# Pairwise square sums, token-column norms and moved waits in a two-layer hybrid backbone on one core

## The chip, the cores and the metric

One NeuronCore of one Trainium2 chip (trn2) runs the kernel. The time is device microseconds of one execution, and the runs of the kernel before give 1271.9 us as their median.

## The reference, cut to what matters

Two layers work on 256 latent tokens (`x`) and 256 context tokens (`ctx`) of 1024 channels, in float32. Each layer normalises and modulates the stream, multiplies it by a combined input matrix, runs a gated convolution and windowed attention beside each other, normalises both, multiplies by an output matrix and adds the gated result. Then it normalises and modulates again and runs a SwiGLU (layer 0) or a top-2-of-8 expert SwiGLU (layer 1). Layer 1 leaves out the context's output.

```python
def rmsnorm(x, g):
    xf = x.astype(jnp.float32)
    y = xf * lax.rsqrt(jnp.mean(xf * xf, axis=-1, keepdims=True) + EPS)
    return (y * g.astype(jnp.float32)).astype(x.dtype)
def modulate(x, shift, scale):
    return x * (1 + scale) + shift
...
    sh1, sc1, g1, sh2, sc2, g2 = jnp.split(sc @ w_ada[layer] + b_ada[layer], 6, axis=-1)
    xn = modulate(rmsnorm(h, norm1_g[layer]), sh1, sc1)
    ...
    y = merge_groups(y_conv, y_attn, g_conv, g_attn, w_out[layer])
    h = h + g1 * y
    xn2 = modulate(rmsnorm(h, norm2_g[layer]), sh2, sc2)
    h = h + g2 * channel_mixer(layer, xn2, ...)
```

## The kernel before, in words

**Layout.** The residual stream `h` lies with channels on the 128 partitions: eight blocks (k = 0 to 7) of 512 columns, latent tokens first, context tokens behind them. Layer 1's second norm covers the latent 256 alone. Every engine has its program written out by hand, and semaphores order them.

**Products.** A weight matrix comes in chunks of 1 MB through two slots. SyncE's queue loads a chunk (`load`, L284) when VectorE has done with the slot's former one. ScalarE rounds it to its high part (`split_hi`, L276), VectorE subtracts for the low part (`split_lo`, L282), and TensorE multiplies high by high, high by low and low by high (L309 to L311), in `gemm_chunk` or, where the right-hand side is only just being made, in `gemm_first` (L324). The output product of a layer has four chunks of 256 output channels (j = 0 to 3). Behind each, VectorE adds the gated result to `h` (L1928) and raises `h_mixed`.

**The norms.** There are four, keyed (layer, norm); (0, 0) has a way of its own and stays. For the three later ones ScalarE squares each block of `h` (`norm_sq`, L542) into two alternating buffers. TensorE multiplies each square by a matrix of ones into one PSUM bank (`norm_pe`, L581), so that each partition holds the sum for each token. ScalarE takes the root of that (`root_act`, L562) and VectorE the reciprocal (`root_dve`, L587), both 512 (or 256) columns wide. Then, in units of 256 tokens, VectorE multiplies `h` by gain and reciprocal root (L602), ScalarE adds the shift to form the high part `xh` (L574), and VectorE forms the low part `xl` (L607), which `gemm_first` waits for.

**Around the norm (0, 1).** In the output product of layer 0, the order on ScalarE for each j is: high part of the next chunk, then the squares of the two blocks that the chunk before made. On VectorE it is: low part of the next chunk, wait for chunk j, update `h`. TensorE sums the two squares behind chunk j. Behind the last of the squares it multiplies eight strips of layer 1's modulation weights (`layer_1_strips`, L434, 64 records) and begins the up product. GpSimd's queue (POOL) issues the loads of these strips, 1 MB each, in one go when the merged attention output is complete (L2005).

**Around the norm (1, 0).** At the end of the second down product VectorE updates `h` block by block (L1981), sixteen instructions of 256 columns. ScalarE squares, TensorE sums the eight squares, then waits for all of `h` and adds up the remaining modulation groups (`mod_rows`, L452: eight products, sixteen records, into bank `SUM_BANK`), then begins layer 1's input product.

**Around the norm (1, 1).** In the output product of layer 1, ScalarE for j = 3 does the high part of the first expert chunk (`m_hi`, L1217), then squares blocks 4 and 5, then the high part of the second expert chunk. VectorE does the low part of the first expert chunk (`m_lo`, L1224) and the eight diagonals for g2 (L1939) between its updates of `h` for j = 2 and j = 3. TensorE sums the squares, transposes `h` in two halves (`residual_pe`, L1055), multiplies the g2 diagonals (L1060) and goes on to the route of the experts (L1025, L1046). The experts' weights come through a ring of six slots, which is loaded ahead from the output product on.

```python
            for k in range(k0, k1):
                pe.wait_ge(sem("sq"), KT * q + k + 1)
                pe.matmul(ps[:, norm_bank(key), 0:w], ones, tmp[:, k % 2, 0:w], start=k == 0,
                          stop=k == KT - 1).then_inc(sem("sq_used"), 1)
```

Of the kernel before, what the change touches and what calls it, by code (L numbers as in the profile page):

```python
# [122 lines left out]
def hybrid_backbone(nc, x, c, ctx, c_ctx, w_ada, b_ada, norm1_g, norm2_g, w_in, conv_w, q_norm_g, k_norm_g,  # L123
# [5 lines left out]
    with ExitStack() as stack:  # L129
# [63 lines left out]
        z_strips, _ = at("z_strips", Z, [P, 4, 2 * D])  # L193
        ada0 = [at("ada0_a", ZONE, [P, 4, 2 * D])[0], at("ada0_b", A, [P, 4, 2 * D])[0]]
# [197 lines left out]
        SUM_BANK, COL_BANK = 5, 6  # L392
# [41 lines left out]
        def layer_1_strips(pe):  # L434
            pe.wait_ge(sem("strip_l1"), 16 * KT)
            for k in range(KT):
                for b in range(4):
# [14 lines left out]
        def mod_rows(pe, phase):  # L452
            pe.wait_ge(sem("ada_used"), ada_base[phase + 1])
            n = 2 * len(sums(phase))
            for v, (s, gi) in enumerate(sums(phase)):
                for half in range(2):
# [73 lines left out]

        def norm_sq(act, key, k0=0, k1=KT):
            q, w = 2 * key[0] + key[1], norm_w[key]
            for k in range(k0, k1):
# [6 lines left out]
                if k >= 2:  # L540
                    act.wait_ge(sem("sq_used"), KT * q + k - 1)
                act.activation(tmp[:, k % 2, 0:w], h[:, k, 0:w], ACT.Square).then_inc(sem("sq"), 1)  # L542
# [16 lines left out]
        def root_act(act, key):  # L559
            q, w = 2 * key[0] + key[1], norm_w[key]  # L560
            act.wait_ge(sem("sq_used"), KT * (q + 1))
# [15 lines left out]
        def norm_pe(pe, key, k0=0, k1=KT):  # L577
            q, w = 2 * key[0] + key[1], norm_w[key]
            for k in range(k0, k1):
                pe.wait_ge(sem("sq"), KT * q + k + 1)  # L580
                pe.matmul(ps[:, norm_bank(key), 0:w], ones, tmp[:, k % 2, 0:w], start=k == 0,  # L581
                          stop=k == KT - 1).then_inc(sem("sq_used"), 1)

        def root_dve(dve, key):
            q, w = 2 * key[0] + key[1], norm_w[key]
            dve.wait_ge(sem("std"), q + 1)
            dve.reciprocal(rstd[:, 0, 0:w], std[:, 0, 0:w]).then_inc(sem("rstd"), 1)  # L587

        def norm_dve(dve, key):
# [4 lines left out]
            dve.wait_ge(sem("rstd"), q + 1)  # L594
            dve.wait_ge(sem("gain_out"), mods_at[key])
            units = KT * w // SEQ
            for u in range(units + 2):
                if u < units:
                    k, s = norm_unit(key, u)
                    if u >= 4:  # L600
                        dve.wait_ge(sem("xh" if key == (1, 1) else "xl"), 2 * KT * q + u - 3)
                    dve.scalar_tensor_tensor(tmp4[:, u % 4, :], h[:, k, span(s)], gain[:, layer, norm, s, k:k + 1],  # L602
                                             rstd[:, 0, span(s)], ALU.mult, ALU.mult).then_inc(sem("tn"), 1)
# [453 lines left out]

# [620 lines left out]
        def _(pe):  # L1678
# [21 lines left out]
            for layer in range(DEPTH):  # L1700
# [19 lines left out]
                for j in range(OUT_CH):  # L1720
# [6 lines left out]
                    if j >= 1:  # L1727
                        norm_pe(pe, (layer, 1), 2 * j - 2, 2 * j)
                norm_pe(pe, (layer, 1), KT - 2, KT)
                if layer == 0:  # L1730
                    layer_1_strips(pe)
# [43 lines left out]
                    norm_pe(pe, (1, 0))  # L1775
                    pe.wait_ge(sem("h_ffn"), 2 * KT)
# [10 lines left out]
        def _(act):  # L1787
# [33 lines left out]
            for layer in range(DEPTH):  # L1821
# [17 lines left out]
                for j in range(OUT_CH):  # L1839
                    if j < OUT_CH - 1 or layer == 0:  # L1840
# [3 lines left out]
                    if j >= 1:  # L1844
# [200 lines left out]
```

## Time and profile before

| what | us |
|---|---|
| median of 3 runs | 1271.9 |
| lowest and highest of them | 1271.89, 1274.14 |
| the profiled execution | 1272.6 |
| its span in the profile | 1270.8 |
| TensorE (PE) busy | 1191.4 (94%) |
| VectorE (DVE) busy | 819.0 (64%) |
| ScalarE (ACT) busy | 582.5 (46%) |

PE is the matrix engine and PEld its weight loads, DVE is VectorE, ACT ScalarE, POOL GpSimd, SP SyncE; a q behind a name is that engine's queue of transfers. Times in the rows are microseconds from the start of the span. A float32 matmul is two records in the trace, a transpose is one. A record's length holds a tail that overlaps the next record, so the start of one to the start of the next is its cost in a row. Brackets at the end of a timeline row hold the idle time ahead of it and what ended that.

### The profile page before, as it was taken

To read this page: it belongs to the slowest core of one execution; us is meant where nothing else is said; L and a number is where in the kernel's file an instruction comes from. 1 tells how busy PE (TensorE), PEld (TensorE's weight loads), DVE (VectorE), ACT (ScalarE), POOL (GpSimd) and SP (SyncE) were. 2 spreads that over 40 slices of the span, in tenths; PEclk is the share of its full clock that TensorE was granted. 3 is DMA by queue.
4 is the path that set the end of the run, shared out by engine and by line. 5 is a ranking of instruction groups with operands and counts; after the bars stand their busy time and mean duration, and the time that the engine had idled before them with its cause. 6 is when DMAs were issued, how large, how long until landed. Compare 5 with 4: busy or idle time off the path is not lost.

```text
span 1270.8 us, 15491 instructions
## 1 busy us (share of the span) xinstructions
PE 1191.4 (94%) x5992; PEld 949.3 (75%) x5992; DVE 819.0 (64%) x954; ACT 582.5 (46%) x627; POOL 32.0 (3%) x64
## 2 busy tenths in 40 slices
PE   4899989799999999999997997889999999999996
PEld 2576655575888888888875875878888888888884
DVE  2736368727455544232236678578888988989895
ACT  3423247615222211222225446457676766767751
POOL 0000000100100000000000000000000000000000
PEclk8899999899999999999999999889999999999998
DMA  9764610281655453223232340449989989989970
GB/s 370 274 226 155 232 34 2 88 309 62 236 177 210 173 201 99 79 87 100 99 99 67 100 133 2 170 171 354 346 325 341 366 317 343 368 311 345 366 275 35
DMA packets 95687, 255.70 MB, mean 201 GB/s; under 512 B 6350, under 2 KB 55686, under 8 KB 91526
## 3 DMA queue, kind: packets, MB, share of 16 engines
q1 hardware_dynamic: 86224, 212.77, 46.6%
q0 software_dynamic: 8064, 41.95, 8.7%
q8 instruction: 40, 0.66, 0.2%
q10 hardware_dynamic: 1334, 0.13, 0.1%
q14 instruction: 25, 0.20, 0.1%
HBM read 253.77 MB, written 1.05 MB: 201 GB/s over the span
## 4 chain that ended last, share of the span: by engine, by line
PE 83%; DVE 10%; ACT 3%; issue 1%; DMA 1%; ACTq 0%; DVEq 0%
PE ps L309 24%; PE ps L311 24%; PE ps L310 24%; PE ps L1240 1%; PE ps L738 1%; DMA router<-in_moe_router_dram 1%; PE ps L581 1%; PE ps L420 1%; DVE tmp L602 1%; DVE wl L282 1%; PE ps L771 1%; PE ps L755 1%; DVE xl L607 1%; DVE mwl L1224 1%; DVE mx L821 1%
## 5 line engine op out<-in xcount | busy, mean ns | idle before, releaser
L1224 DVE TENSOR_TENSOR mwl<-mraw,mwh 128x2816 fp32r<-128x2816 f32 (+1 forms) x96 | 294.5, 3088 | 33.0 <-ACT mwh L1217 32.9
L309 PE MATMUL ps<-xh,wh 128*128 128x512 f32 (+1 forms) x768 | 287.3, 374 | 19.3 <-DVE xl L607 7.9
L310 PE MATMUL ps<-xl,wh 128*128 128x512 f32 (+1 forms) x768 | 281.3, 366 | 0.0
L311 PE MATMUL ps<-xh,wl 128*128 128x512 f32 (+1 forms) x768 | 281.2, 366 | 0.0
L1217 ACT ACTIVATE mwh<-mraw 128x2816 fp32r<-128x2816 f32 (+1 forms) x96 | 245.9, 2561 | 71.7 <-PE ps L311 71.7
L282 DVE TENSOR_TENSOR wl<-raw,wh 128x2048 fp32r<-128x2048 f32 x59 | 135.1, 2290 | 186.7 <-ACT wh L276 186.5
L309 PEld LDWEIGHTS ps<-xh,wh 128*128 128x128 f32 x768 | 147.3, 192 | 56.1 <-issue 17.2
L276 ACT ACTIVATE wh<-raw 128x2048 fp32r<-128x2048 f32 x59 | 112.5, 1908 | 114.9 <-PE ps L311 95.5
L311 PEld LDWEIGHTS ps<-xh,wl 128*128 128x128 f32 x768 | 147.1, 192 | 23.3
L310 PEld LDWEIGHTS ps<-xl,wh 128*128 128x128 f32 x768 | 147.4, 192 | 22.7 <-issue 0.7
L309 PE MATMUL ps<-mwh,xg_h 128*128 128x512 f32 (+1 forms) x384 | 144.8, 377 | 1.6 <-DVE hg L1467 1.6
L311 PE MATMUL ps<-mwh,xg_l 128*128 128x512 f32 (+1 forms) x384 | 144.0, 375 | 0.0
L310 PE MATMUL ps<-mwl,xg_h 128*128 128x512 f32 (+1 forms) x384 | 143.6, 374 | 0.0
L309 PEld LDWEIGHTS ps<-mwh,xg_h 128*128 128x128 f32 x384 | 72.2, 188 | 13.7 <-issue 1.9
L310 PEld LDWEIGHTS ps<-mwl,xg_h 128*128 128x128 f32 x384 | 72.1, 188 | 11.6
L311 PEld LDWEIGHTS ps<-mwh,xg_l 128*128 128x128 f32 x384 | 72.0, 187 | 10.5
L309 PE MATMUL ps<-mwh,ht_h 128*128 128x512 f32 x176 | 70.1, 398 | 4.0 <-DVE mwl L1224 4.0
L1828 ACT ACTIVATE z<-ps 128x1024 f32<-128x1024 f32 (+1 forms) x18 | 15.0, 833 | 119.2 <-PE ps L311 119.2
L310 PE MATMUL ps<-mwl,ht_h 128*128 128x512 f32 x176 | 69.6, 395 | 0.0
L311 PE MATMUL ps<-mwh,ht_l 128*128 128x512 f32 x176 | 69.6, 395 | 0.0
L309 PE MATMUL ps<-hid_h,wh 128*128 128x512 f32 x176 | 68.5, 389 | 0.0
L310 PE MATMUL ps<-hid_l,wh 128*128 128x512 f32 x176 | 68.5, 389 | 0.0
(237 smaller groups left out, 1388.5 us busy)
## 6 DMA issues: line engine op xcount, KB each, us to landing
mraw<-in_moe_w_dram SPq DMA_DIRECT2D x128, 704.0 KB, 6.4
raw<-in_ffn_w_dram SPq DMA_DIRECT2D x33, 1024.0 KB, 5.3
mraw<-in_moe_w_dram SPq DMA_DIRECT2D x24, 1024.0 KB, 6.4
mraw<-in_moe_w_dram SPq DMA_DIRECT2D x40, 512.0 KB, 7.6
strip_w<-in_w_ada_dram POOLq DMA_DIRECT2D x19, 1024.0 KB, 6.9
raw<-in_w_in_dram SPq DMA_DIRECT2D x18, 1024.0 KB, 5.5
ada<-in_w_ada_dram POOLq DMA_DIRECT2D x32, 512.0 KB, 5.3
raw<-in_w_out_dram SPq DMA_DIRECT2D x8, 1024.0 KB, 5.3
```

The source lines that it names most:

```text
L276: act.activation(wh[:, s, :], raw[:, s, :], ACT.Copy).then_inc(sem("hi_done"), 1)
L282: dve.tensor_tensor(wl[:, s, :], raw[:, s, :], wh[:, s, :], ALU.subtract).then_inc(sem("lo_done"), 1)
L309: pe.matmul(out_ap, lh, rh, start=first, stop=False)
L310: pe.matmul(out_ap, lh, rl, start=False, stop=False)
L311: return pe.matmul(out_ap, ll, rh, start=False, stop=last)
L420: last = pe.matmul(ps[32 * b:32 * b + 32, STRIP_BANK, :], cs_wide[:, k, :], strip_w[:, t % 3, b * 512:(b + 1) * 512], start=k == 0, stop=k ...
L581: pe.matmul(ps[:, norm_bank(key), 0:w], ones, tmp[:, k % 2, 0:w], start=k == 0, stop=k == KT - 1).then_inc(sem("sq_used"), 1)
L602: dve.scalar_tensor_tensor(tmp4[:, u % 4, :], h[:, k, span(s)], gain[:, layer, norm, s, k:k + 1], rstd[:, 0, span(s)], ALU.mult, ALU.mult) ...
L607: dve.scalar_tensor_tensor(xl[:, k, span(s)], tmp4[:, (u - 2) % 4, :], modc(layer, s, 3 * norm + SH1, k), xh[:, k, span(s)], ALU.add, ALU. ...
L1217: act.activation(mwh[:, c % 3, 0:n], mraw[:, m_slot(c), 0:n], ACT.Copy).then_inc(sem("mhi"), 1)
L1224: dve.tensor_tensor(mwl[:, m_slot(c), 0:n], mraw[:, m_slot(c), 0:n], mwh[:, c % 3, 0:n], ALU.subtract).then_inc(sem("mlo"), 1)
L1828: act.activation(z[:, 2 * col:2 * col + 2, 0:w], ps[:, b:b + 2, 0:w], ACT.Copy).then_inc(sem(f"z{layer}"), 1)
```

## The change

1. **Pair sums.** VectorE adds the two squares of a pair (`norm_add`) and raises `sq_used`; the third and fourth add of each norm also wait for an earlier sum of TensorE (`sq_sum`). For (1, 0) there are eight square buffers (`sq8`), and the add stands between the updates of `h`.
2. **Token columns.** TensorE takes a block of 128 tokens of the pair sum as the weights and one column of ones as the moving side, so that the sum of each token stands in one column with the tokens on the partitions. Root and reciprocal work on 4 (or 2) columns. VectorE multiplies the identity by each column, and TensorE multiplies ones by these diagonals into bank 7 (`norm_spread`). VectorE's normalisation reads that bank.
3. **Places.** The last pair sum and the spread of (0, 1) stand inside the strips, ahead of the fifth and of the seventh. The sums and the spread of (1, 0) stand inside `mod_rows`, ahead of its third and fourth group; `mod_rows` starts when block 4 of `h` is done, in bank 4 instead of 5. The last pair sum of (1, 1) stands between the two halves of transposes, its spread behind them, ahead of g2.
4. **Squares ahead of parts.** In both output products ScalarE does the squares ahead of the high part of the next chunk, in layer 1 also ahead of the first expert conversion. VectorE does the pair's add ahead of the low part.
5. **Strips held back.** The loads of strips 4 and 5 wait for chunk 0 of the output product, those of 6 and 7 for chunk 1.

```diff
-        SUM_BANK, COL_BANK = 5, 6
+        SUM_BANK, COL_BANK = 4, 6
...
+        def layer_1_strips(pe, last_sum, spread):
             for k in range(KT):
+                pe.wait_ge(sem("strip_l1"), 16 * KT)
+                if k == 4:
+                    last_sum()
+                if k == 6:
+                    spread()
...
             for v, (s, gi) in enumerate(sums(phase)):
+                if v == 2:
+                    for p in range(KT // 2):
+                        norm_pe(pe, (1, 0), p)
+                if v == 3:
+                    pe.wait_ge(sem("h_ffn"), 2 * KT)
+                    norm_spread(pe, (1, 0))
...
+        def pair_sum(key, p):
+            if key == (1, 0):
+                return sq8[:, 2 * p, :]
+            return (std, rstd)[p % 2][:, 1, 0:norm_w[key]]
+
+        def norm_add(dve, key, p):
+            q = 2 * key[0] + key[1]
+            dve.wait_ge(sem("sq"), KT * q + 2 * p + 2)
+            if p >= 2:
+                dve.wait_ge(sem("sq_sum"), KT // 2 * (q - 1) + p - 1)
+            dve.tensor_tensor(pair_sum(key, p), square_of(key, 2 * p), square_of(key, 2 * p + 1), ALU.add).then_inc(
+                sem("sq_used"), 1)
...
-        def norm_pe(pe, key, k0=0, k1=KT):
+        def norm_pe(pe, key, p):
             q, w = 2 * key[0] + key[1], norm_w[key]
+            pe.wait_ge(sem("sq_used"), added(q, p + 1))
+            for b in range(w // P):
+                last = pe.matmul(ps[:, norm_bank(key), b:b + 1], pair_sum(key, p)[:, b * P:(b + 1) * P], ones[:, 0:1],
+                                 start=p == 0 and b == 0, stop=p == KT // 2 - 1 and b == w // P - 1,
+                                 skip_group_check=True)
+            last.then_inc(sem("sq_sum"), 1)
+
+        def norm_spread(pe, key):
+            q, w = 2 * key[0] + key[1], norm_w[key]
+            for b in range(w // P):
+                pe.wait_ge(sem("rstd"), rstd_count(q) + b + 2)
+                last = pe.matmul(ps[:, NORM_BANK, b * P:(b + 1) * P], ones, rstd[:, 0, b * P:(b + 1) * P], start=True,
+                                 stop=True)
+            last.then_inc(sem("spread"), 1)
...
+            nb = w // P
+            dve.reciprocal(std[:, 0, 8:8 + nb], std[:, 0, 0:nb]).then_inc(sem("rstd"), 1)
+            dve.wait_ge(sem("rstd"), rstd_count(q) + 1)
+            for b in range(nb):
+                dve.tensor_scalar(rstd[:, 0, b * P:(b + 1) * P], ident, std[:, 0, 8 + b:9 + b], None, ALU.mult).then_inc(
+                    sem("rstd"), 1)
...
                 last.then_inc(sem("h_ps"), 1)
-
+                if b == 0:
+                    norm_pe(pe, (1, 1), OUT_CH - 1)
+            norm_spread(pe, (1, 1))
...
                     if j >= 1:
-                        norm_pe(pe, (layer, 1), 2 * j - 2, 2 * j)
-                norm_pe(pe, (layer, 1), KT - 2, KT)
+                        norm_pe(pe, (layer, 1), j - 1)
                 if layer == 0:
-                    layer_1_strips(pe)
+                    layer_1_strips(pe, lambda: norm_pe(pe, (0, 1), OUT_CH - 1), lambda: norm_spread(pe, (0, 1)))
...
-                    norm_pe(pe, (1, 0))
-                    pe.wait_ge(sem("h_ffn"), 2 * KT)
+                    pe.wait_ge(sem("h_ffn"), KT + SUM_BANK + 1)
                     mod_rows(pe, 4)
...
                 for j in range(OUT_CH):
+                    if j >= 1:
+                        norm_sq(act, (layer, 1), 2 * j - 2, 2 * j)
                     if j < OUT_CH - 1 or layer == 0:
                         split_hi(act, n + j + 1)
                     if layer and j == OUT_CH - 1:
                         m_hi(act, 0, 0, 0, 0)
-                    if j >= 1:
-                        norm_sq(act, (layer, 1), 2 * j - 2, 2 * j)
...
                 for j in range(OUT_CH):
+                    if j >= 1:
+                        norm_add(dve, (layer, 1), j - 1)
                     if j < OUT_CH - 1 or layer == 0:
                         split_lo(dve, n + j + 1)
...
+                norm_add(dve, (layer, 1), OUT_CH - 1)
                 norm_dve(dve, (layer, 1))
...
                             last.then_inc(sem("h_ffn"), 1)
+                            if part and m >= 2 and m % 2 == 0:
+                                norm_add(dve, (1, 0), m // 2 - 1)
+                    norm_add(dve, (1, 0), KT // 2 - 1)
...
             for k in range(KT):
+                if k >= 4:
+                    pool.wait_ge(sem("gemm_done"), first_chunk[0, "out"] + (k - 2) // 2)
                 layer_1_load(pool, k)
```

## Rows read from the trace of the kernel before

**Rows 1.** The page: the chain that ended last, by engine.

```profile
PE 83%; DVE 10%; ACT 3%; issue 1%; DMA 1%; ACTq 0%; DVEq 0%
```

**Rows 2.** Timeline before layer 0's chunk 3: start, length, engine, line, operation, idle before.

```profile
272.45 1.91 ACT L276 ACTIVATE wh<-raw 128x2048 fp32r<-128x2048 f32 x1 [19.36 <-DMA raw<-in_w_out_dram]
...
274.94 1.98 PE L581 MATMUL ps<-tmp,const 128*128 128x512 f32 x4 [1.38 <-ACT tmp L542]
276.91 0.47 PE L309 MATMUL ps<-xh,wh 128*128 128x512 f32 x1
```

**Rows 3.** DMA: issue of strips; issues to landing; queues' packets from 256 to 258.

```profile
245.54 2.08 POOL L431 DMA_DIRECT2D z_strips<-in_w_ada_dram  x4 [102.88 <-DVE xl L996]
...
strip_w<-in_w_ada_dram POOLq DMA_DIRECT2D x3, 1024.0 KB, 18.1
raw<-in_w_out_dram SPq DMA_DIRECT2D x1, 1024.0 KB, 24.4
...
q0 software_dynamic: 89, 0.72, 86.0%
q1 hardware_dynamic: 90, 0.09, 13.2%
```

**Rows 4.** Timeline behind layer 0's chunk 3, up to the normalisation.

```profile
287.91 1.88 PE L581 MATMUL ps<-tmp,const 128*128 128x512 f32 x4
292.40 3.64 PE L438 MATMUL ps<-z_strips,cs_wide 128*32 128x512 f32 x32
...
292.51 0.69 ACT L562 ACTIVATE std<-ps,const 128x512 f32<-128x512 f32 x1 [1.55 <-PE ps L581]
...
293.23 3.35 DVE L587 RECIPROCAL rstd<-std 128x512 f32<-128x512 f32 x1 [3.46 <-ACT std L562]
296.62 1.27 DVE L602 SCALAR_TENSOR_TENSOR tmp<-h,gain,rstd 128x256 f32<-128x256 f32 x3
```

**Rows 5.** Timeline of the end of layer 1's output product: ACT, DVE, PE.

```profile
814.97 2.56 ACT L1217 ACTIVATE mwh<-mraw 128x2816 fp32r<-128x2816 f32 x1
...
819.00 0.88 DVE L1928 SCALAR_TENSOR_TENSOR h<-ps,mod,h 128x256 f32<-128x256 f32 x2 [2.24 <-PE ps L311]
819.79 3.08 DVE L1224 TENSOR_TENSOR mwl<-mraw,mwh 128x2816 fp32r<-128x2816 f32 x1
...
825.61 0.88 DVE L1928 SCALAR_TENSOR_TENSOR h<-ps,mod,h 128x256 f32<-128x256 f32 x2 [1.16 <-PE ps L311]
...
830.45 1.67 DVE L602 SCALAR_TENSOR_TENSOR tmp<-h,gain,rstd 128x256 f32<-128x256 f32 x4
...
827.96 1.91 PE L1055 MATMUL ps<-const,h 128*128 128x128 f32 x16
829.70 1.95 PE L1060 MATMUL ps<-ada,const 128*128 128x128 f32 x16
```

**Rows 6.** Prices: products with eight columns (timeline); an add of two squares, ns min/median/max.

```profile
835.52 0.61 PE L1029 MATMUL ps<-const,lg_part 128*128 128x8 f32 x4 [0.18 <-DVE lg_part L1096]
...
L549 DVE TENSOR_TENSOR sq_sum<-sq_sum,sq x6: 691/693/694, 25.7 to 29.7; 128x512 f32<-128x512 f32 x6
```

**Rows 7.** A gap and the stretch behind it: busy PE, PEld, DVE, ACT, POOL, granted clock, DMA.

```profile
690.96 0.39 PE L309 MATMUL ps<-xh,wh 128*128 128x256 f32 x1 [3.06 <-DVE wl L282]
...
690.96:696.00 5.04, 5.04 (x29) 5.04 (x30) 2.22 (x1) 0.00 (x0) 0.00 (x0) 0.66 0.79 251
```

**Rows 8.** Timeline between the last down product and layer 1's first normalisation.

```profile
657.73 6.36 DVE L1981 SCALAR_TENSOR_TENSOR h<-ps,mod,h 128x256 f32<-128x256 f32 x16 [1.75 <-PE ps L311]
...
669.81 7.03 PE L458 MATMUL ps<-acc,const 128*8 128x512 f32 x16
...
674.12 1.28 DVE L602 SCALAR_TENSOR_TENSOR tmp<-h,gain,rstd 128x256 f32<-128x256 f32 x3
```

**Rows 9.** The transposes of the first stage by tile: ns min/median/max, first and last start.

```profile
L1683 PE MATMUL ps<-const,xin x32: 272/421/448, 9.8 to 16.1; 128*128 128x128 f32 x32
```

More of the change, by code:

```diff
@@ L193, in hybrid_backbone @@
         z_strips, _ = at("z_strips", Z, [P, 4, 2 * D])
+        sq8, _ = at("sq8", ZONE, [P, KT, TOK])
         ada0 = [at("ada0_a", ZONE, [P, 4, 2 * D])[0], at("ada0_b", A, [P, 4, 2 * D])[0]]
@@ L529, in norm_bank, with added, rstd_count, rstd_of @@
             return 0 if key == (1, 0) else NORM_BANK
+        def added(q, p):
+            return KT + KT // 2 * (q - 1) + p
+        def rstd_count(q):
+            return (0, 1, 2 + NBLK, 3 + 2 * NBLK)[q]
+        def rstd_of(key, s):
+            return rstd[:, 0, span(s)] if key == (0, 0) else ps[:, NORM_BANK, span(s)]
+        def square_of(key, k):
+            return sq8[:, k, 0:norm_w[key]] if key == (1, 0) else tmp[:, k % 2, 0:norm_w[key]]
+        def pair_sum(key, p):
[9 more added lines that the diff above has]
+                sem("sq_used"), 1)
         def norm_sq(act, key, k0=0, k1=KT):
@@ L539, in norm_sq @@
                     continue
-                if k >= 2:
-                    act.wait_ge(sem("sq_used"), KT * q + k - 1)
-                act.activation(tmp[:, k % 2, 0:w], h[:, k, 0:w], ACT.Square).then_inc(sem("sq"), 1)
+                if k >= 2 and key != (1, 0):
+                    act.wait_ge(sem("sq_used"), added(q, k // 2))
+                act.activation(square_of(key, k), h[:, k, 0:w], ACT.Square).then_inc(sem("sq"), 1)
         def first_sum(dve):
@@ L560, in root_act @@
             q, w = 2 * key[0] + key[1], norm_w[key]
-            act.wait_ge(sem("sq_used"), KT * (q + 1))
+            if key == (0, 0):
+                act.wait_ge(sem("sq_used"), KT)
+            else:
+                act.wait_ge(sem("sq_sum"), KT // 2 * q)
+                w = w // P
             act.activation(std[:, 0, 0:w], ps[:, norm_bank(key), 0:w], ACT.Sqrt, bias=eps, scale=1.0 / D).then_inc(
@@ L586, in root_dve @@
             dve.wait_ge(sem("std"), q + 1)
-            dve.reciprocal(rstd[:, 0, 0:w], std[:, 0, 0:w]).then_inc(sem("rstd"), 1)
+            if key == (0, 0):
+                dve.reciprocal(rstd[:, 0, :], std[:, 0, :]).then_inc(sem("rstd"), 1)
+                return
+            nb = w // P
[4 more added lines that the diff above has]
+                    sem("rstd"), 1)
         def norm_dve(dve, key):
@@ L593, in norm_dve @@
                 root_dve(dve, key)
-            dve.wait_ge(sem("rstd"), q + 1)
+            if key == (0, 0):
+                dve.wait_ge(sem("rstd"), 1)
+            else:
+                dve.wait_ge(sem("spread"), q)
             dve.wait_ge(sem("gain_out"), mods_at[key])
@@ L602, in norm_dve @@
                     dve.scalar_tensor_tensor(tmp4[:, u % 4, :], h[:, k, span(s)], gain[:, layer, norm, s, k:k + 1],
-                                             rstd[:, 0, span(s)], ALU.mult, ALU.mult).then_inc(sem("tn"), 1)
+                                             rstd_of(key, s), ALU.mult, ALU.mult).then_inc(sem("tn"), 1)
                 if u >= 2 and key != (1, 1):
```

6 lines of the change are left out of this document (removed).

## The prediction

> **What bounds it now.** I read the chain of waits first: TensorE holds 83% of it and VectorE 10% [rows 1]. So time is to be had only where TensorE waits, or where it does work that can go. The change touches three such places, the ends of the stages in front of three norms. I read each in the timelines, engine by engine, and the DMA view beside them. Call the four parts of an output product chunks 0 to 3.
>
> In layer 0, chunk 3's weights (w_out) reach ScalarE at 272.45. TensorE has waited 1.38 us for squares that stand behind their conversion and begins chunk 3 at 276.91 [rows 2]. The transfer took 24.4 us, beside eight 1 MB strips issued from 245.54 on [rows 3]. After chunk 3 come sums, strips, a 3.35 us reciprocal, and the normalisation starts at 296.62 [rows 4]. In layer 1 the same end runs from 819.0 to 830.45, with the first expert conversion in its midst [rows 5].
>
> **The prices.** A pair of squares now costs TensorE two 512-column sums, four records of about 0.43 us (1.7 us; half for 256 tokens) [rows 4]. It becomes a VectorE add (0.69 us for 512 columns, some 0.42 for 256 by the same rate) and four (two) products of 128x128 weights with one column. No row has one column; the nearest has eight: four records, two products, in 0.61 us, 0.26 of it the tail [rows 6], so 0.23 a product, 0.9 us a pair. The loaded weights set that, so I take it; bounds are 0 and the old 1.7 us. The reciprocal of 512 columns (3.35 us) becomes one of four (under 0.2), four 128x128 diagonals (0.2 each: eight fill the time between 822.8 and 824.45, 1.16 ahead of 825.61 [rows 5]) and four 128-column products of two records each (0.9 us; sixteen such records took 1.95 us [rows 5]). The root falls from 0.69 us [rows 4], I allow 0.3. The move of the sum bank costs nothing of itself; what it permits is in stretch B.
>
> **Stretch A, layer 0.** Counting back from 274.94 [rows 2], chunk 2 ends at 273.56, began about 262.5 and chunk 1 ended at 260.8, chunk 0 near 249.9. The change takes 0.8 us off the sums after chunk 1. Does w_out come sooner? Strips 4 and 5 are now issued at 249.9, 6 and 7 at 260.8. While both queues hold work they alternate packet by packet: 89 packets and 0.72 MB against 90 packets and 0.09 MB in two us [rows 3]. So w_out's share depends on whether a strip is in flight, not on how many. Strip 5 landed at 266.2 (the second of the middle three, issued 248.1, 18.1 us [rows 3]). Strips 6 and 7, issued at 260.8, are in the queue well before strip 5 has drained. It never runs dry, and w_out lands at 272.45 as before. The other queues have room: behind the waiting strips POOL holds only the ada loads, which wait for the strips' products anyway; the strips themselves land near 272 again and are needed after chunk 3, at 289; SP's next load (ffn) is issued some 3 us later, since VectorE's split for chunk 2 now stands behind squares and an add, and it queues behind w_out as before. Splitting w_out takes 4.3 us: chunk 3 starts at 276.8, at most 0.15 us earlier. But TensorE is done with chunk 2 and its cheap sums at 273.5: its idle time grows from 1.4 to 3.3 us. After an idle gap of 3.06 us the granted clock averaged 0.66 over the next 5.0 us [rows 7]: 3.4 us at 1.2 instead of 2.4 GHz, 1.7 us lost. I take that price here; the other end is none, as after 1.38 us.
>
> Behind chunk 3 (time T, 287.91 before): a pair sum 0.9, strips 0 to 3 3.4; h, squares and add are ready at T+3.8, so the last sum ends at T+5.3; strips 4 and 5 to T+7.0, root, reciprocal and diagonals beside them to T+6.9; the spread ends at T+7.9, and the normalisation starts at T+8.1 in place of T+8.7 (296.62 less 287.91 [rows 4]). Its units are paced by VectorE either way; reading the factor from PSUM costs what the h update pays for its PSUM operand, 0.40 a unit (sixteen in 6.36 us [rows 8]), no more than now. A gives 0.15+0.6 = 0.75 us, less 1.7: **+0.95 us**.
>
> **Stretch B, into layer 1.** Sixteen h updates run 657.73 to 664.1; the eight 512-column sums end at 669.8, the modulation sums take 7.0 us, the normalisation starts at 674.12 [rows 8]. Now four modulation sums come first. They wait for h part 4; VectorE, with one add inside, has it at 662.4, no later than TensorE's own end (662.3) by more than 0.1. Pair 0 is summed at 666.8. Here is a new wait: the third add stands ahead of h part 7 on VectorE and waits for that sum, though it overwrites nothing. So part 7 ends at 668.4, its square at 669.1, the last add at 669.8, the last pair sum at 670.8; root, reciprocal and diagonals lie under modulation sums 4 and 5 (to 672.5), the spread ends at 673.45, the normalisation starts at 673.6. **-0.5 us**; from -1.5 (that wait short) to +1.7 (a half-clock stretch in a row of one-column products).
>
> **Stretch C, layer 1's output.** Chunk 2 ends at 818.8, 0.2 ahead of its h update [rows 5]; a chunk is 5.75 us. With two pair sums of 0.45 for 0.86 it ends at 818.4, chunk 3 at 824.6 instead of 825.4. The weight splits now stand behind squares: chunk 2's VectorE part, 2.29 us, is done near 812.2 and its product starts at 812.65, so that still holds, with 0.4 us to spare. What doesn't hold is the first expert conversion. Before, ScalarE did it at 814.97, in idle time, and VectorE's part followed the h update at 819.79 (3.08 us), then the diagonals (1.65 us), with 1.16 us left before the last update at 825.61 [rows 5]. Now ScalarE has squares 4 and 5 ahead of it, which wait for h at 819.5: squares (0.7, less than the 0.88 of the h updates) to 820.2, conversion (2.56) to 822.8, VectorE's part to 825.9, diagonals to 827.6, the add to 828.0, and only then the last h update, to 828.9 instead of 826.5: 2.4 us late. TensorE idles 824.6 to 828.0, 3.4 us but for one small sum to 828.9.
>
> At full clock: eight transposes (sixteen in 1.9) to 829.9, last pair sum 830.6, second transposes 831.6, spread 832.1, normalisation 832.25 against 830.45 (+1.8); g2's sixteen records now follow to 834.0, where before they ended at 831.65, and the route's transposes stand behind them: late by 2.35. At half clock up to the spread: 830.65, 831.55, 833.3, 834.2; normalisation 834.3; g2 at full clock ends at 836.05: +4.4. The gap being longer than the 3.06 us one, I take **+4.4 us**, with 2.35 as the lower end. The experts' ring is full by then in both kernels, so a late route moves everything behind it.
>
> **Sum.** +0.95 -0.5 +4.4 = +4.85 us on the profiled execution's 1272.6 (its span is 1270.8, the rest lies around it and doesn't change), 1277.4. That execution lies 0.7 above the median of the runs, 1271.9; the difference carries over, so **1276.7**.
>
> **Rivals.**
> - **The clock holds somewhere.** It falls in C alone: -0.75-0.5+4.4, 1275.0 (0.12). In A alone: 0.95-0.5+2.35, 1274.7 (0.06). In neither: 1.1 us, 1273.0 (0.08). For it: the clock stayed full after 1.38 us, and small sums stand in both gaps; against: the 3.06 us gap [rows 7].
> - **w_out early, ends not slower.** Its place is the hold before strips 6 and 7. If these come after strip 5 has drained, w_out has the engines alone and its remaining third is done in about 1 us. From a landing before 269.2 on (273.5 less 4.3) chunk 3 follows without a gap: A is -0.75-3.3, no lost clock. The sum is -4.05-0.5+4.4 = -0.15, 1271.7; with C at full clock 1269.7. For it: only 4 to 6 MB of strips, not 8, are then ahead; against: strip 6 is issued 5.4 us before strip 5 lands, and the alternation doesn't depend on the number queued. Together 0.12.
> - **The expert conversion holds nobody.** Then C has h at 825.5, the normalisation 3.4 us later at 828.9: -1.5. The sum is -1.05, 1270.8 (0.06); with w_out early too, -6.05, 1265.8 (0.04). Against it: program order on VectorE.
> - **Transposes don't lift the clock.** If they leave it at 1.2 GHz until the route is through, g2 takes 3.4 and the thirty-two records after it 6.8 us (at 0.21 each): from 834.2 to 844.4, against 831.65 and 3.7 us, 835.35; +9.05, in all 1281.4 (0.06). The thirty-two transposes of the first stage went from 421 ns (median) to 272 within one unbroken run [rows 9], 272 being what they take at full clock: transposes do lift it. The Trainium skill, TensorE: Matmul & The Clock Gate, Part 4: PE-mode transpose, says the full clock doesn't engage for transposes, which don't count as busy in the same way; the trace disagrees, so this stays small.
>
> **How the numbers follow.** My case has 0.46. Faster or slower by 0.2%, 2.5 us, is about what a measurement of this kernel can tell from no change. Slower: my case, C's stretch alone, half of A's alone, the transposes, 0.66 after rounding. Faster: both gains together and some of the early w_out and of the free conversion, 0.12. The rest, 0.22, is same. The range 1270.6 to 1279.8 leaves out the two ends (0.10) and the fringes of mine and of the early w_out.
>
> **What would show it.** In the changed profile: w_out issued near 248 and landing after 24 us; over 3 us idle ahead of chunk 3 and a granted clock under 1 behind it; pair sums of 0.9 us; normalisation 8.1 us after chunk 3. In layer 1, ScalarE's first expert conversion behind squares 4 and 5, VectorE's update of the last chunk waiting for nothing but its own queue, 2 to 3 us late, the clock at half in the transposes. I am wrong if w_out lands before 269, if the last update follows chunk 3 directly, or if one-column products cost well over 0.23 us.

## The result and the profile after

The changed kernel takes 1278.8 us (median of 5 runs, 1278.6 to 1281.1) against 1271.9 (5 runs) for the kernel before: ratio 1.0057, interval 1.0045 to 1.0069. The forecast was 1276.7 within 1270.6 to 1279.8, slower at 0.66. The profiled execution took 1278.8 us, its span is 1276.8 (1270.8 before), its mean granted clock 0.969 (0.976). Line numbers are those of the changed kernel, in experiments 8 and 11 those of the kernel before.

| landmark | before | after | difference |
|---|---|---|---|
| strips issued (GpSimd) | 245.54 | 244.00 | -1.54 |
| layer 0's second norm, normalisation | 296.62 | 297.41 | +0.79 |
| first update of the stream behind the last down product | 657.73 | 660.03 | +2.30 |
| layer 1's first norm, normalisation | 674.12 | 677.98 | +3.86 |
| layer 1's output product, end of chunk 1 | 812.20 | 817.03 | +4.83 |
| layer 1, the route's logits copied (VectorE) | 835.04 | 842.58 | +7.54 |
| end of the span | 1270.8 | 1276.8 | +6.0 |

The differences between neighbouring lines are what each stretch costs: A +2.33, B +1.56, C +2.71, and four pieces that the change doesn't touch: -1.54 ahead of A, +1.51 between A and B, +0.97 between B and C, -1.54 behind C.

**Stretch A.** Timeline of the changed kernel, all engines, then the DMA view of 235 to 300 us (issues, KB, us from issue to landing).

```profile
244.00 2.08 POOL L432 DMA_DIRECT2D z_strips<-in_w_ada_dram  x4 [101.85 <-DVE xl L1057]
...
271.07 1.91 ACT L277 ACTIVATE wh<-raw 128x2048 fp32r<-128x2048 f32 x1 [8.86 <-DMA raw<-in_w_out_dram]
275.52 0.77 PE L310 MATMUL ps<-xh,wh 128*128 128x512 f32 x1 [3.57 <-DVE wl L283]
...
288.93 0.95 PE L621 MATMUL ps<-const,std 128*128 128x1 f32 x8
293.38 1.05 PE L621 MATMUL ps<-const,rstd 128*128 128x1 f32 x8
...
294.76 0.18 DVE L641 RECIPROCAL std<-std 128x4 f32<-128x4 f32 x1 [2.07 <-ACT std L602]
294.98 0.87 DVE L644 TENSOR_SCALAR rstd<-const,std 128x128 f32<-128x128 f32 x4
296.21 1.16 PE L630 MATMUL ps<-rstd,const 128*128 128x128 f32 x8
297.41 1.26 DVE L663 SCALAR_TENSOR_TENSOR tmp<-h,gain,ps 128x256 f32<-128x256 f32 x3 [1.56 <-PE ps L630]
```

```profile
strip_w<-in_w_ada_dram POOLq DMA_DIRECT2D x3, 1024.0 KB, 13.2
...
raw<-in_w_out_dram SPq DMA_DIRECT2D x1, 1024.0 KB, 24.5
```

Read the square brackets first: TensorE idles 3.57 us where it idled 1.38 [rows 2], and what ends it is VectorE's split of chunk 3, which hangs on the transfer. Three of the four held strips are in the first row; they land sooner after their issue (13.2 for 18.1 us [rows 3]); w_out does not. The chain behind chunk 3 is 0.4 us longer than forecast (8.5 us from chunk 3 to the normalisation for 8.1), though the reciprocal is 0.18 us in place of 3.35 [rows 4].

The granted clock of four stretches of the changed kernel, where 1.00 is 2.4 GHz and 0.50 would be 1.2 GHz throughout (length, busy PE, PEld, DVE, ACT, POOL, then the clock, the DMA share and GB/s):

```profile
275.50:281.50 6.00, 5.98 (x16) 4.73 (x17) 3.61 (x6) 2.95 (x3) 0.00 (x0) 0.56 0.56 175
...
314.20:320.20 6.00, 6.00 (x19) 4.79 (x20) 3.56 (x3) 1.69 (x1) 1.05 (x2) 0.72 0.79 269
673.30:676.80 3.50, 3.50 (x6) 0.39 (x5) 1.05 (x5) 0.26 (x1) 0.00 (x0) 0.52 0.01 2
833.40:837.40 4.00, 3.95 (x21) 3.95 (x22) 1.07 (x4) 1.90 (x4) 1.91 (x4) 0.57 1.00 411
```

The first of these answers the gap ahead of chunk 3, the second a gap of 1.82 us ahead of the second up chunk, which was there before too. In the kernel before, the clock was 1.00 in the six microseconds behind both places. A fifth stretch bears on the piece between B and C. The gap of 3.06 us in layer 1's input product is there in both kernels; behind it the clock was 0.66 over 5.04 us before [rows 7], and it is 0.50 over the same length here:

```profile
694.80:699.84 5.04, 5.04 (x24) 5.04 (x25) 2.17 (x1) 0.00 (x0) 0.00 (x0) 0.50 0.79 247
```

**Stretch B.** Timeline of the changed kernel, DVE and PE, between the last down product and layer 1's first normalisation.

```profile
660.03 2.44 DVE L2045 SCALAR_TENSOR_TENSOR h<-ps,mod,h 128x256 f32<-128x256 f32 x6 [1.75 <-PE ps L312]
...
664.71 3.60 PE L469 MATMUL ps<-acc,const 128*8 128x512 f32 x8
...
668.24 2.96 PE L621 MATMUL ps<-const,sq 128*128 128x1 f32 x24
669.40 0.69 DVE L564 TENSOR_TENSOR sq<-sq 128x512 f32<-128x512 f32 x1 [2.57 <-PE ps L621]
...
672.32 1.05 PE L621 MATMUL ps<-const,sq 128*128 128x1 f32 x8 [1.12 <-DVE sq L564]
673.31 3.54 PE L469 MATMUL ps<-acc,const 128*8 128x512 f32 x4
...
676.78 1.16 PE L630 MATMUL ps<-rstd,const 128*128 128x128 f32 x8
...
677.98 1.26 DVE L663 SCALAR_TENSOR_TENSOR tmp<-h,gain,ps 128x256 f32<-128x256 f32 x3 [3.18 <-PE ps L630]
```

The new wait of the third add is there (VectorE idles 2.57 us, TensorE 1.12). The four records of modulation sums that stand between the last token sum and the spread take 3.54 us; at full clock eight of them took 3.60. From the first update to the normalisation it is 17.95 us, before 16.39 [rows 8].

**Stretch C.** Timeline of the end of layer 1's output product in the changed kernel, to be held against [rows 5].

```profile
817.03 0.51 PE L621 MATMUL ps<-const,std 128*128 128x1 f32 x4
...
824.97 4.98 ACT L1280 ACTIVATE mwh<-mraw 128x2816 fp32r<-128x2816 f32 x2
827.61 3.09 DVE L1287 TENSOR_TENSOR mwl<-mraw,mwh 128x2816 fp32r<-128x2816 f32 x1 [3.30 <-ACT mwh L1280]
...
832.52 0.87 DVE L1991 SCALAR_TENSOR_TENSOR h<-ps,mod,h 128x256 f32<-128x256 f32 x2
832.66 0.61 PE L621 MATMUL ps<-const,std 128*128 128x1 f32 x4 [3.07 <-DVE std L564]
833.45 1.78 PE L1116 MATMUL ps<-const,h 128*128 128x128 f32 x8 [0.18 <-DVE h L1991]
...
835.74 1.73 PE L1116 MATMUL ps<-const,h 128*128 128x128 f32 x8
...
837.75 1.95 PE L1123 MATMUL ps<-ada,const 128*128 128x128 f32 x16
837.95 3.22 DVE L663 SCALAR_TENSOR_TENSOR tmp<-h,gain,ps 128x256 f32<-128x256 f32 x8 [1.06 <-PE ps L630]
```

The expert conversion starts 10.0 us later than in [rows 5] (824.97 against 814.97). The whole stretch begins 4.83 us later, so 5.2 us of that are its new place. VectorE waits 3.30 us for it, and the last update of the stream has no idle time ahead of it: it stands in its own queue. Sixteen transposes in two blocks take 3.5 us (1.91 before), almost all of it at half clock. Chunk 3 ends at 829.43: its last record starts at 829.31, one every 0.12 us (832.66 less 3.07 gives 829.59, which holds that record's tail). From there to the normalisation it is 8.52 us; before it was 5.04 (from 825.41).

### The profile page after: what moved, and what is told of

Its sections match the earlier page's. It is cut to its first block, busy times and chain, and to the rows that moved or that the text cites. A ratio compares the mean times of both kernels' runs of the same rounds, so it can differ in the third digit from the quotient of the medians.

```text
span 1276.8 us, 15620 instructions
## 1 busy us (share of the span) xinstructions
PE 1191.7 (93%) x6044; PEld 957.3 (75%) x6044; DVE 820.3 (64%) x976; ACT 581.5 (46%) x627; POOL 31.9 (3%) x64
## 4 chain that ended last, share of the span: by engine, by line
PE 80%; DVE 10%; ACT 4%; DMA 3%; issue 2%; ACTq 0%; DVEq 0%
PE ps L310 23%; PE ps L312 23%; PE ps L311 23%; DMA raw<-in_w_out_dram 2%; DVE wl L283 1%; DMA router<-in_moe_router_dram 1%; PE ps L799 1%; PE ps L1303 1%; PE ps L421 1%; DVE tmp L663 1%; PE ps L816 1%; PE ps L832 1%; DVE mwl L1287 1%; DVE xl L668 1%; ACT mwh L1280 1%
## 5 line engine op out<-in xcount | busy, mean ns | idle before, releaser
L310 PEld LDWEIGHTS ps<-mwh,xg_h 128*128 128x128 f32 x384 | 72.2, 188 | 14.4 <-issue 1.9
L312 PE MATMUL ps<-hid_h,wl 128*128 128x512 f32 x176 | 68.5, 389 | 0.0
```

The lines of the kernel that those rows point to most:

```text
L310: pe.matmul(out_ap, lh, rh, start=first, stop=False)
L312: return pe.matmul(out_ap, ll, rh, start=False, stop=last)
```

## The experiments

Each ratio is against runs of the kernel before on the same chip, with its 95% interval; 0.1% is 1.3 us. The changed kernel's is 1.0057 (1.0045 to 1.0069); where an interval overlaps that one, the gain is no more than an estimate. Unless said otherwise the edit is one to the changed kernel.

**1. No hold of the strips.**

```
-                if k >= 4:
-                    pool.wait_ge(sem("gemm_done"), first_chunk[0, "out"] + (k - 2) // 2)
```

> Strips 4 to 7 of the first FFN are sent as soon as the transfers of w_out are issued, as before the change; all else as in the changed kernel. Theory (the landing of w_out depends on the rate that the strips' transfers take beside it, not on how many of them wait behind the first four, as four strips keep it just as busy as eight): w_out still lands 24 to 25 us after its issue, the third chunk's split starts at the same place and the time is that of the changed kernel within 2 us. Rival (the hold does what it is for): w_out lands 3 us or more later, the third chunk waits longer, and the time rises by 3 us or more. Second rival (the hold costs, because the strips' splits come late): 1 to 2 us faster.

Measured: 1280.7 us, 1.0067 (1.0050 to 1.0084). w_out lands 24.5 us after its issue, exactly as with the hold, and the last chunk's gap and half clock are unchanged. The hold as the change has it doesn't bring w_out sooner, and no cost of it shows within the intervals.

**2. w_out first.** Strips 4 to 7 wait for w_out's last chunk.

```
-                if k >= 4:
-                    pool.wait_ge(sem("gemm_done"), first_chunk[0, "out"] + (k - 2) // 2)
+                if k == 4:
+                    last_out = first_chunk[0, "out"] + OUT_CH - 1
+                    pool.wait_ge(sem(f"raw_in{last_out % 2}"), 16 * (last_out // 2 + 1))
```

> Strips 4 to 7 wait until the last quarter of w_out has landed; all else as in the changed kernel. Theory (w_out shares the DMA engines with strips; with fewer strips beside it the last quarter comes early, the split, the idle 3.57 us of TensorE ahead of the last chunk of layer 0 and the half clock behind it go): last quarter in 13 to 20 us after issue, time 4 to 6 us under the changed kernel, near 1273. Rival (the four strips that are in flight already set the rate): landing still at 22 us or more, and time within 1 us of the changed kernel. Second rival (the strips now come late to the first FFN): w_out early, but the time no lower, with a wait of the first up chunk for a strip's split.

Measured: 1272.8 us, 1.0007 (0.9996 to 1.0017), 6 us under the changed kernel. Timeline (GpSimd, TensorE):

```profile
262.66 1.57 POOL L432 DMA_DIRECT2D strip_w<-in_w_ada_dram  x3 [15.24 <-DMA raw<-in_w_out_dram]
...
284.18 0.95 PE L621 MATMUL ps<-const,std 128*128 128x1 f32 x8
```

The transfer in the DMA view:

```profile
raw<-in_w_out_dram SPq DMA_DIRECT2D x1, 1024.0 KB, 14.5
```

14.5 us in place of 24.5, and from the strips' issue (245.33) to the end of chunk 3 it is 38.85 us, against 44.93. TensorE shows no gap there. The first four strips are still in flight beside w_out here. What decides is when the strips' queue runs empty: beside strips w_out moved 0.10 MB in two microseconds (252 to 254), alone 0.70 MB (260 to 262). In the changed kernel strips are in flight up to some 270 us, and in the kernel before the two queues alternated packet by packet [rows 3]. The Trainium skill, DMA: Bandwidth & Descriptors, Queues, rings and completion order, has a DMA engine take turns among its queues by whole packets; by that rule too a hold helps only if it empties the other queue.

**3. The expert conversion first.**

```
+                    if layer and j == OUT_CH - 1:
+                        m_hi(act, 0, 0, 0, 0)
                     if j >= 1:
                         norm_sq(act, (layer, 1), 2 * j - 2, 2 * j)
                     if j < OUT_CH - 1 or layer == 0:
                         split_hi(act, n + j + 1)
-                    if layer and j == OUT_CH - 1:
-                        m_hi(act, 0, 0, 0, 0)
```

> In layer 1 the first expert conversion is put ahead of the last squares again, on ScalarE; all else as in the changed kernel. Theory (the end of layer 1 is late because VectorE waits for that conversion, 3.30 us, and the tail of the norm stands behind it): the last update of the stream follows the last chunk at once and the squares come no later than the sum needs them; 2.4 to 4.4 us under the changed kernel, near 1275. Rival (the tail is late because of the half clock of the transposes, not because of the order on ScalarE): under 1 us less. Opposite rival (the squares come 2.5 us later behind a conversion that is 4.98 us for two, and the sum waits for them): no faster, or up to 2 us slower.

Measured: 1274.9 us, 1.0023 (1.0011 to 1.0034), 4 us under the changed kernel. Timeline of its end of layer 1 (DVE, PE):

```profile
830.43 0.88 DVE L1991 SCALAR_TENSOR_TENSOR h<-ps,mod,h 128x256 f32<-128x256 f32 x2 [0.42 <-PE ps L312]
...
831.36 1.10 PE L1116 MATMUL ps<-const,h 128*128 128x128 f32 x8 [0.63 <-DVE h L1991]
...
834.81 3.23 DVE L663 SCALAR_TENSOR_TENSOR tmp<-h,gain,ps 128x256 f32<-128x256 f32 x8 [0.61 <-PE ps L630]
```

The last update is again released by TensorE. From the end of chunk 3 (830.23) to the normalisation it is 4.6 us, less than the 5.0 of before, and the transposes run at full clock. The new norm form is sound in C; what cost was the order on ScalarE, with the gap and the half clock that came of it.

**4. The third add waits for no sum** (in B, where it overwrites nothing).

```
-            if p >= 2:
+            if p >= 2 and key != (1, 0):
```

> At the norm behind the first FFN the third pair's add no longer waits for the first pair's token sums (here it overwrites nothing that is still read); all else as in the changed kernel. Theory (the wait of 2.57 us of VectorE delays the sums by 1.12 us and adds to the gap of TensorE): the wait goes, the later column sums start 1 to 2.5 us sooner, 1 to 2.5 us under the changed kernel. Rival (the columns' sums are bound by TensorE's own order: down chunks, sums, 7 us of one-column products): the wait goes and the time stays within 0.5 us. The half clock of the last four one-column products may fall away or move with it, which is worth up to 1.7 us either way.

Measured: 1277.3 us, 1.0039 (1.0027 to 1.0052): 1.5 us less by the medians, 2.3 by the ratios, and the intervals overlap. Timeline (DVE, PE):

```profile
661.89 2.44 DVE L2045 SCALAR_TENSOR_TENSOR h<-ps,mod,h 128x256 f32<-128x256 f32 x6 [1.75 <-PE ps L312]
...
666.57 3.60 PE L469 MATMUL ps<-acc,const 128*8 128x512 f32 x8
670.10 3.73 PE L621 MATMUL ps<-const,sq 128*128 128x1 f32 x32
673.76 2.37 PE L469 MATMUL ps<-acc,const 128*8 128x512 f32 x4
676.06 2.08 PE L630 MATMUL ps<-rstd,const 128*128 128x128 f32 x8
...
678.18 1.26 DVE L663 SCALAR_TENSOR_TENSOR tmp<-h,gain,ps 128x256 f32<-128x256 f32 x3 [2.93 <-PE ps L630]
```

16.3 us from first update to normalisation. That is no price of the wait: experiment 7 has the same edit and takes 18.1 us there, as its token sums fall to half clock too (5.05 us for the 3.73 here). The token sums now follow on without a gap, yet TensorE is slow behind them: the 2.08 us of the spread were 1.16 in the changed kernel. So the half clock in B needs no idle time of TensorE.

**5. The gap of A filled,** and **6. the gap of C filled.** Both with

```
+                    for _ in range(4):
+                        pe.matmul(ps[:, 6, :], ones, const[:, 0:512], start=True, stop=True)
```

in 5 behind the token sums after chunk 2 of layer 0, in 6 behind chunk 3 of layer 1.

> In layer 0, behind the token sums of the norm's second pair, TensorE runs four 512-column fp32 products of ones with a table into a bank that nobody reads; all else as in the changed kernel. They fill its idle time of 3.57 us ahead of the last chunk, and the wait for w_out stays. Theory (part A costs twice: by the gap, and by the half clock that follows it): the last chunk starts within 0.5 us of where it did but at full clock, the stretches at half clock behind it go, and the time is 2 to 3 us under the changed kernel. Rival (the half clock isn't set off by the idle time but is due anyway): it stays, time within 0.5 us.

> In layer 1, behind the last chunk of the attention's output product, TensorE runs the same four products into a bank that nobody reads; all else as in the changed kernel. They fill its wait of 3.07 us for the last pair's add. Theory (the token sums, transposes and spreads behind that wait run at half clock because TensorE had been idle): the eight transposes take 1.1 us for eight in place of 1.7, the tail is 1.3 to 2 us shorter, time 1 to 2 us under the changed kernel, and VectorE's wait of 3.30 us for the expert conversion stays. Rival (the tail hangs on ScalarE and VectorE alone, and TensorE's rate is hidden): transposes fast, time within 0.5 us.

Measured in 5: 1276.2 us, 1.0039 (1.0024 to 1.0053). Timeline (PE), then the clock of the same stretch as above:

```profile
272.04 3.68 PE L1794 MATMUL ps<-const 128*128 128x512 f32 x8
...
275.81 0.47 PE L310 MATMUL ps<-xh,wh 128*128 128x512 f32 x1
```

```profile
275.50:281.50 6.00, 5.91 (x26) 4.74 (x26) 3.60 (x7) 2.96 (x3) 0.00 (x0) 1.00 0.54 175
```

Chunk 3 starts no sooner after the strips' issue (31.6 us, 31.5 in the changed kernel) but at full clock, and ends 2.3 us sooner: some 2.3 of the 6 us that experiment 2 won were clock, the rest the wait.

Measured in 6: 1278.7 us, 1.0061 (1.0046 to 1.0075), no gain. The profile shows what was meant: the transposes take 1.10 and 1.07 us for eight, the clock from 830 to 834 is 1.00, and the tail from chunk 3's end to the normalisation is 7.46 in place of 8.52. VectorE's 3.30 us wait stays. Of stretch C about 1.1 us is clock here; the four runs spread over 5.6 us, more than that. The profiled run is the fastest of them (1274.95 us). In it the gap of 3.05 us in layer 1's input product, at the same moment as in the changed kernel (694.79 for 694.75), is followed by full clock: 1.00 over the 5.04 us in which the changed kernel has 0.50. That is 2.5 us of its lead, and nothing of the filler's.

**7. Edits 2, 3 and 4 together.**

> The changed kernel with three edits together: the later strips wait for w_out's last quarter, the first expert conversion stands ahead of the last squares of layer 1, and the third add of the norm behind the first FFN waits for no sum. Theory (the three losses lie one behind another and add up): the three single runs gave 6.0, 3.9 and 1.5 us under the changed kernel, so 11.4 together, 1267.4, which is 4 to 5 us under the kernel before. Rival (gaps that vanish only move the half clock to other gaps, so that the gains don't add): 1269 to 1272.

Measured: 1264.9 us (6 runs, 1261.5 to 1267.9), 0.9942 (0.9929 to 0.9954): 1.15% under the changed kernel, where the three alone gave 0.50, 0.34 and 0.18, 1.02 in sum. They add up within the intervals, and the kernel is faster than both by a difference that the measurement can tell.

**8. The kernel before, with w_out first,** and **11. that kernel with two filler products** behind the sums of chunk 2 (its expectation calls it the third-last chunk; it is the last but one).

> The kernel before with one edit: strips 4 to 7 wait for the last quarter of w_out. Theory (TensorE's idle 1.38 us ahead of the last chunk is due to w_out's late landing alone): landing 14 to 15 us after its issue in place of 24.4, the wait shrinks to under 0.6 us, and the time falls by 1 to 2 us, near 1270.8. Rival (the 6.0 us that this hold gave in the changed kernel is worth as much here): 5 to 6 us lower, near 1266.5. Second rival (the gap only moves on): within 0.5 us of the kernel before.

> The kernel before with w_out first, and with two 512-column fp32 products that nobody reads behind the sums of the third-last chunk of layer 0: 1.84 us more work on TensorE, where it has no idle time now. It shifts all that follows. Theory (whether the idle 1.78 us ahead of the second up chunk is followed by half clock depends on the moment at which it comes; it came at 311.8 with half clock and in the kernel before at 313.5 without): the half clock there goes, which gives 1.5 us back, so that 1.84 us of work cost 0.3 us or less in the time, and the profile has full clock up to 690 us as in the kernel before. Rival (a shift moves everything and changes no clock): 1.8 us slower than that kernel, near 1274.3, with the half clock of 3.4 us still at the same gap.

Measured: 8 took 1272.5 us, 1.0003 (0.9993 to 1.0012); 11, with more work, 1271.4 us, 0.9990 (0.9980 to 1.0000). In 8 w_out lands in 14.4 us and the 1.38 us idle is gone, but the time isn't. Timeline and clock, 8:

```profile
311.83 0.50 PE L309 MATMUL ps<-xh,wh 128*128 128x512 f32 x1 [1.78 <-DVE wl L282]
```

```profile
311.80:317.80 6.00, 5.97 (x19) 4.80 (x20) 3.60 (x3) 1.72 (x1) 1.06 (x2) 0.72 0.80 274
```

And 11, with the same gap 1.36 us later:

```profile
313.19 0.50 PE L309 MATMUL ps<-xh,wh 128*128 128x512 f32 x1 [1.81 <-DVE wl L282]
```

```profile
313.20:319.20 6.00, 6.00 (x26) 4.98 (x27) 3.56 (x3) 1.68 (x1) 1.06 (x2) 1.00 0.80 271
```

The same idle time of 1.8 us is followed by half clock in one and by full clock in the other. In its profile 8 is 1.65 us ahead of the kernel before at the end of chunk 3 and level with it behind this gap: the gain was given back there. The 1.84 us of filler in 11 cost nothing that shows.

**9, 10 and 12. Other orders in B.** 9 is 7, and 10 is the changed kernel with edit 4, both with sums and spread one modulation row earlier; 12 is 7 with one pair's sums behind each of the first four modulation products.

```
-                if v == 2:
+                if v == 1:
                     for p in range(KT // 2):
                         norm_pe(pe, (1, 0), p)
-                if v == 3:
+                if v == 2:
```

In 12 the loop of `norm_pe` goes out, and behind each product stands instead:

```
+                    if v < 2:
+                        norm_pe(pe, (1, 0), 2 * v + half)
```

> The kernel with the three edits together, and with a fourth: at the norm behind the first FFN all token sums go ahead of the second row of the modulation sums (not the third), and the spread ahead of the third row (not the fourth). Theory (TensorE does two rows, 3.60 us, and then all the sums, 3.73 us, so the last sum ends by its own order and not by the last square): the last sum comes 1.5 us sooner against the first update of that FFN, the normalisation too, and the time falls by another 1.5 us, near 1263.4. Rival (this is covered by other work behind it, or the half clock comes instead): 1265 to 1267.

> The changed kernel with two edits of its part B alone: the third add waits for no sum, and the sums and the spread each go one row of the modulation sums earlier. Theory (part B costs 1.56 us by the order in which TensorE does rows and sums, and by the half clock of the third row in the way of the spread): the normalisation starts 14.5 us after the first update of the stream, against 17.95 in the changed kernel, 16.3 with the first edit alone and 16.4 in the kernel before; time 3 to 3.5 us under the changed kernel, near 1275.5. Rival (a half clock falls on the sums instead): 16 us or more, and at most 1.5 us under the changed kernel.

> The kernel with the three edits together, and at the norm behind the first FFN one pair's eight one-column products (0.95 us) after each of the first four 512-column products of the modulation rows (0.9 us), in place of all 32 in a row behind two whole rows. In each of the five profiles so far where the 32 stand in a row (or 24 and 8) TensorE fell to half clock at their end or within them. Theory (32 one-column products in a row, and the gap beside them, don't keep the clock up; with products of 512 columns between, they do): no half clock between the first update of the stream and the normalisation, the last sum ends 7.4 us after the first row's start, and the normalisation starts 16.0 us after the first update (18.1 with the three edits alone, 17.95 in the changed kernel, 16.4 before); 1.5 to 2.5 us under the kernel with the three edits, near 1263. Rival (the clock falls all the same, as four short stretches are still nearly idle for it): half clock in the stretch and 17.5 us or more, time 1265 to 1266.

Measured: 9 took 1265.3 us, 0.9956 (0.9942 to 0.9969), no better than 7; 10 took 1278.6 us, 1.0047 (1.0032 to 1.0063), no better than 4; 12 took 1268.3 us, 0.9959 (0.9946 to 0.9972). From the first update to the normalisation the profiles have 15.3 us in 9, 16.8 in 10, 18.1 in 7 and 17.1 in 12: the last sum does come sooner, but a slow stretch follows it each time, of a length that varies. The profiled runs of 7 and 12 are also the slowest of theirs and that of 9 the fastest, so these four figures don't rank the orders. My expectation that alternating holds the clock fell. Timeline of 12 (PE), and its clock in two neighbouring stretches:

```profile
666.87 1.02 PE L466 MATMUL ps<-acc,const 128*8 128x512 f32 x2
667.83 1.05 PE L620 MATMUL ps<-const,sq 128*128 128x1 f32 x8
668.81 3.33 PE L466 MATMUL ps<-acc,const 128*8 128x512 f32 x4
```

```profile
665.00:669.00 4.00, 4.00 (x22) 2.16 (x22) 0.69 (x1) 1.60 (x3) 0.00 (x0) 1.00 0.00 0
669.00:672.60 3.60, 3.60 (x7) 0.80 (x6) 1.05 (x5) 0.18 (x1) 0.00 (x0) 0.53 0.01 2
```

TensorE is busy without a break and still falls to half.

## Why the forecast held, and which of its terms did not

The direction and the range held, and two of the three mechanisms, A's and C's, did too. But no term has the size forecast, and B has not even the sign. A, B and C together cost 6.60 us in the profile for the 4.85 forecast: A came out 1.4 us over, B 2.1 over, C 1.7 under. The four untouched pieces, which the forecast left out, sum to -0.60. That the median lies only 2.1 us from the forecast is in part luck.

- **A, forecast +0.95, measured +2.33.** The mechanism is as told. w_out took 24.5 us hold or no hold (experiment 1), the gap was 3.57 (3.3 forecast), a pair sum 0.95 (0.9), the normalisation 8.5 us after chunk 3 (8.1). The mis-sized term is the price of the half clock behind the gap: chunk 3 took 13.41 us in place of 11.00, 2.4 lost where I had 1.7 from [rows 7]; experiment 5 gives 2.3 us of it back. The other 0.7 lie in the start of chunk 3 (+0.15 for -0.15) and in the tail (-0.23 for -0.6).
- **B, forecast -0.5, measured +1.56.** This is the step that failed. The wait of the third add came as told: less the 2.30 us by which the stretch begins later, the last pair sum ends at 671.0 (670.8 forecast). What the sum had wrong is the clock behind it. It put the four records of modulation sums between the last pair sum and the spread at full clock, some 1.7 us; from start to start they took 3.47. Half clock stood only in the upper end (+1.7), and there in the one-column products; in the changed kernel it fell on the 512-column products behind them. No run prices the wait alone: with it gone the stretch took 16.3 us in experiment 4 and 18.1 in 7, 17.95 in the changed kernel.
- **C, forecast +4.4, measured +2.7** at the route's logits (+3.1 at the end of g2's products, for which the 4.4 was worked out). Chunk 3 ends 0.8 us sooner after chunk 1, as forecast. The order on VectorE, the late last update (2.1 us for 2.4) and the transposes at half clock all came. The mis-sized term is the price of that half clock: 2.05 us in the forecast, 1.06 in experiment 6 (8.52 less 7.46). Eight transposes at half clock took 1.57 us from start to start, where the forecast had 1.75, the pair sum 0.72 for 0.9, the spread, at full clock again, 0.65 for 0.9; and at full clock the pair sum waits for VectorE's add instead, so that eight transposes stand for 1.21 us and not 1.0. With the conversion back in its place the tail is 0.5 us shorter than before (experiment 3).
- **The rivals.** "W_out early" was rightly small, and experiment 2 shows what it was worth: 6 us, with the landing at 14.5. "The expert conversion holds nobody" did not happen. "Transposes don't lift the clock" did not happen either: behind sixteen transposes, sums and a spread at half clock, g2's sixteen records took 1.95 us at full clock, as in [rows 5]. That TensorE may be pulled down without a gap stood only as a bound.
- **Not foreseen:** the untouched pieces. The 1.51 us between A and B fall in the stretch of the 1.82 us gap at 314.19; experiments 8 and 11 show that such a gap may or may not be followed by half clock. The 0.97 between B and C fall behind the 3.06 us gap, 0.50 over 5.04 us for 0.66 before, and 1.00 in experiment 6. Of the -1.54 ahead of A, 1.0 lies behind the gap at the start of layer 0's attention, where the clock was 0.72 over six microseconds before (172.7 to 178.7) and is 1.00 after. Of the -1.54 behind C, 0.9 lies behind the route, at 0.52 over 10.6 us before (838.0 to 848.6) and 0.50 over 6.8 us after (847.4 to 854.2). These two were read from the granted clock alone and not tried.

## What to carry to other kernels

A hold on a bulk transfer helps only when it leaves the urgent transfer alone on the DMA engines; a hold released while earlier bulk is still in flight does nothing, so look at the landing time and not at the number of loads queued. Before moving a piece of work behind one that waits, look at who waits for it on the next engine: putting one conversion ahead of two squares again won the 4 us of experiment 3. And when a product of 512 columns is traded for small ones, count not only their time but the clock of what follows them, above all if that is on the way to a spread.

## What the runs showed of the hardware

- In all eleven profiles in which the norm behind the first FFN takes its sums by one-column products, TensorE is at half clock within or right behind them; in the three with 512-column sums (before, 8 and 11) the clock is 1.00 from 660 to 680 us. In 4, 7 and 12 it had no idle time there. Whether it is the column count or the short work between loads was not told apart.
- The same idle time of 1.8 us at the same place was followed by half clock or not, 1.36 us apart (experiments 8 and 11); the 3.06 us gap at 695 us by a clock of 0.50 or of 1.00 (changed kernel and experiment 6), though it came at the same moment. In 21 runs the kernel before spread from 1268.0 to 1273.6 us, the fastest at a mean granted clock of 0.982, the slowest at 0.975. The Trainium skill, TensorE: Matmul & The Clock Gate, Part 1: The HAM clock gate, says that one and the same kernel has a different number of slow matmuls at its start from run to run; what varies here lies in the middle of the kernel as well. So a single edit worth under 2 us can't be priced here from one profile.
- Beside strips w_out moved 0.10 MB in two microseconds, alone 0.70 MB (experiment 2).
